# A modulation vector of layer 1 moved in front of the out-projection, and more of the shared gate and up placed between two routers

### What does this kernel compute?

```python
for li in range(DEPTH):                      # 2 layers
    m = jnp.split(silu(c) @ w_ada[li] + b_ada[li], 6)     # six modulation vectors, for each group its own c
    h = rmsnorm(y, g_pre_mix[li]) * (1 + m[1]) + m[0]
    ...                                      # attention heads, concatenated in cat
    y = y + m[2] * rmsnorm(cat @ w_out[li], g_post_mix[li])
    h = rmsnorm(y, g_pre_ffn[li]) * (1 + m[4]) + m[3]
    s = sigmoid(h @ w_router[li])            # then top 4 groups of experts, top 8 experts
    ...
    hid = silu(h @ w_gate) * (h @ w_up)      # per expert, D=1024 to 256
    routed = (hid * gates) @ w_down
    shared = (silu(h @ ws_gate) * (h @ ws_up)) @ ws_down
    y = y + m[5] * rmsnorm(routed + shared, g_post_ffn[li])
```

### What does the change do?

Layer 1's vector 5 (the gate on the experts' output) is computed before its out-projection, in bank 7, as layer 0 already does with a vector of its own; the two blocks of its weights stand ahead of the out-projection's blocks in the static list. Nothing follows the out-projection any more in layer 1. Between router 0 and group 1's transposes layer 1 now runs four eighths of group 0's shared gate and up instead of one; one eighth follows router 1 as before, and the remaining three (before: six) follow `scores`. Layer 0 keeps its order.

```diff
-BEFORE_OUT = (1, 0)
-AFTER_OUT = ((1, 1), (1, 5))
+BEFORE_OUT = ((1, 0), (1, 5))
+AFTER_OUT = ((1, 1), None)
+WITH_FIRST_ROUTER = (1, 4)
...
     for vector in IN_SCORES[layer]:
         out += halves(vector)
-    if layer == 0:
-        out += halves(BEFORE_OUT)
+    out += halves(BEFORE_OUT[layer])
...
-                if l == 0:
-                    modulate(BEFORE_OUT, 7)
+                modulate(BEFORE_OUT[l], 7)
                 out_projection(0, {4: spread_first})
                 out_projection(1, {0: lambda: spread_next(3), 3: lambda: spread_next(4)})
...
                 transpose_rows(0, 0, "t (p j) -> t j p")
-                modulate(AFTER_OUT[l], 5)
+                if AFTER_OUT[l]:
+                    modulate(AFTER_OUT[l], 5)
                 pe.wait_ge(router_in, 32 * (l + 1))
                 router(0)
                 wsg = use_block(pe, l, ("shared_gu",)).rearrange("p (g j n) -> p g j n", g=2, j=KT)
-                shared_gate_up(0, range(1))
+                shared_gate_up(0, range(WITH_FIRST_ROUTER[l]))
                 pe.wait_ge(h_ready, NG * (2 * l + 1) + 2)
                 transpose_rows(1, 0, "t (p j) -> t j p")
...
                 router(1)
-                shared_gate_up(0, range(1, 2))
+                shared_gate_up(0, range(WITH_FIRST_ROUTER[l], WITH_FIRST_ROUTER[l] + 1))
                 scores()
-                shared_gate_up(0, range(2, KT))
+                shared_gate_up(0, range(WITH_FIRST_ROUTER[l] + 1, KT))
                 pe.wait_ge(bcast, BCAST * (4 * l + 4))
                 shared_gate_up(1, range(1))
                 ranks()
...
                 low_weights(l, "out", 0)
-                if l == 0:
-                    finish_vector(7)
+                finish_vector(7)
                 low_weights(l, "out", 1)
...
-                finish_vector(5)
+                if AFTER_OUT[l]:
+                    finish_vector(5)
                 rows_out(3 * l + 2, 1)
```

### What does the profiler show before the change?

The page is one execution under the profiler, slowest core; times in us unless marked ns, Lnnn a source line. Parts: engine busy times, 40 slices in busy tenths (PEclk is TensorE's granted clock), DMA queues, the critical chain, the costliest instruction groups (busy, mean ns, idle before and its releaser), DMA issues.

```text
span 1317.3 us, 25757 instructions
## 1 busy us (share of the span) xinstructions
PE 1149.4 (87%) x10158; PEld 719.0 (55%) x10158; DVE 434.9 (33%) x1188; ACT 300.6 (23%) x562; POOL 62.8 (5%) x85
## 2 busy tenths in 40 slices
PE   6998999999887787878899989999988888887977
PEld 4776756655454453534457876565554454453533
DVE  0644664222212212212246385622212212212213
ACT  1523542211111111101144365211111111111102
POOL 0230000000000000000032101000000000000000
PEclk9998999999899999989899999999989889988989
DMA  9789678999999999999995955899999999999995
GB/s 365 266 317 406 260 320 323 422 420 413 420 421 422 421 422 422 422 422 422 420 403 200 342 193 226 352 409 421 414 420 421 422 421 422 421 422 422 422 420 216
DMA packets 86328, 497.80 MB, mean 378 GB/s; under 512 B 7728, under 2 KB 7728, under 8 KB 36336
## 3 DMA queue, kind: packets, MB, share of 16 engines
q1 hardware_dynamic: 84416, 491.48, 91.3%
q0 software_dynamic: 1840, 5.31, 1.0%
HBM read 494.14 MB, written 2.62 MB: 377 GB/s over the span
## 4 chain that ended last, share of the span: by engine, by line
PE 47%; DMA 44%; ACT 3%; SPq 2%; issue 1%; DVE 1%; DVEq 0%; POOL 0%; POOLq 0%; ACTq 0%
DMA weights<-in_w_up 39%; PE PS L1055 20%; PE PS L810 8%; PE PS L1099 4%; DMA weights<-in_w_in 3%; PE PS L895 3%; PE PS L1021 3%; PE PS L972 2%; PE PS L1037 2%; DMA weights<-in_w_ada 2%; PE PS L832 1%; PE PS L1014 1%; SPq L454 1%; ACT x_parts L1300 1%; ACT weights_split L1189 1%
## 5 line engine op out<-in xcount | busy, mean ns | idle before, releaser
L1055 PE MATMUL PS<-weights,gathered 128*32 128x256 f32 (+1 forms) x5248 | 405.3, 418 | 124.2 <-DMA weights<-in_w_up 87.2
L1055 PEld LDWEIGHTS PS<-weights,gathered 128*32 128x32 f32 (+1 forms) x5248 | 229.2, 126 | 316.1 <-DMA weights<-in_w_up 104.4
L1099 PE MATMUL PS<-weights,hiddenT 128*32 128x512 f32 (+1 forms) x1312 | 184.0, 599 | 1.9 <-ACT hiddenT L1352 0.9
L1836 DVE SCALAR_TENSOR_TENSOR hidden<-PS,slot_gate,silu 128x256 f32<-128x256 f32 x50 | 24.2, 483 | 481.2 <-ACT silu L1334 481.2
L1334 ACT ACTIVATE silu<-PS 128x256 f32<-128x256 f32 x50 | 19.3, 385 | 506.1 <-PE PS L1055 506.1
L1021 PE MATMUL PS<-pick_rows,x_parts 128*128 128x384 f32 (+2 forms) x616 | 114.7, 335 | 0.0
L1355 ACT ACTIVATE y_hi<-PS 128x512 fp32r<-128x512 f32 x100 | 59.7, 597 | 222.6 <-PE PS L1099 222.6
L1021 PEld LDWEIGHTS PS<-pick_rows,x_parts 128*128 128x128 f32 x616 | 98.6, 188 | 20.3 <-issue 20.3
L1099 PEld LDWEIGHTS PS<-weights,hiddenT 128*32 128x32 f32 (+1 forms) x1312 | 50.5, 116 | 96.4 <-issue 90.3
L1850 DVE TENSOR_TENSOR y_lo<-PS,y_hi 128x512 fp32r<-128x512 f32 x100 | 69.2, 692 | 88.1 <-ACT y_hi L1355 88.1
L810 PE MATMUL PS<-weights_split,hT_high 128*128 128x512 f32 x320 | 77.7, 398 | 2.7 <-ACT hT_high L1170 2.6
(11 more groups left out here) (281 smaller groups left out, 1021.7 us busy)
## 6 DMA issues: line engine op xcount, KB each, us to landing
weights<-in_w_gate SPq DMA_DIRECT2D x128, 1024.0 KB, 13.3
weights<-in_w_up SPq DMA_DIRECT2D x128, 1024.0 KB, 15.2
weights<-in_w_down SPq DMA_DIRECT2D x128, 1024.0 KB, 15.2
weights<-in_w_ada SPq DMA_DIRECT2D x24, 2048.0 KB, 14.2
weights<-in_w_in SPq DMA_DIRECT2D x9, 2048.0 KB, 11.2
weights<-in_w_out SPq DMA_DIRECT2D x4, 2048.0 KB, 17.1
weights<-in_w_in SPq DMA_DIRECT2D x2, 1024.0 KB, 24.2
weights<-in_ws_gate SPq DMA_DIRECT2D x2, 1024.0 KB, 4.7
```

The lines of the kernel that those rows point to most:

```text
L1055: last = mm(PS[a:z, 4, half * F:(half + 1) * F], xgT[:, (b + 1) % 3, j, a:z], w[e][:, half, j, :], start=j == 0, stop=j == KT - 1, tile_po ...
L1099: last = mm(PS[a:z, bank, :], hidT[:, j, a:z], w[e][:, j, n * HALF:(n + 1) * HALF], start=j == 0, stop=j == FT - 1, tile_position=(0, a), ...
```

### How long did it take before?

| what | value |
|---|---|
| time, median of 3 runs | 1318.55 us (1317.74 to 1319.06) |
| profiled execution: time, span | 1319.08 us, 1317.3 us |
| TensorE busy | 1149.4 us (87%) |
| DMA queue q1, share of 16 engines | 91.3% |
| all DMA, mean over the span | 378 GB/s |
| chain that ended last | PE 47%, DMA 44%, ACT 3% |
| layer 1, vector 5: its 64 matmuls, between group 0's transposes and its router | 808.01 to 811.67 us |
| layer 1, one eighth of a group's shared gate and up (2 matmuls, all at 128x512) | about 0.90 us (14 of them took 6.28 us) |
| layer 1, first matmul of the first visit to the experts | 838.18 us |
| layer 1, load of expert 4's gate, issued by the sync engine | 843.28 us |
| DMA, 780 to 790 us and 835 to 840 us | 0 and 423 GB/s |
| DMA, each stretch of 10 us from 860 to 900 us | 415 to 421 GB/s |

### What was predicted before the run?

A TensorE, VectorE and ScalarE chain bounds the kernel where the change acts, the expert weight stream from the second visit on; 1318.6 + 2.1 = 1320.7 us, range 1318.9 to 1322.2 us.

### What happened to the run time?

The kernel needs nearly the same time, 0.45% more.

The changed kernel took 1324.33 us (median of 20 runs, 1320.49 to 1335.15) beside 1318.78 us for the kernel before (median of 20 runs, 1316.99 to 1322.52). The ratio is 1.0045, with a 95% interval of 1.0033 to 1.0056: by the ratio slower by 5.9 us, 4.4 to 7.4 us (the two medians lie 5.6 us apart). The profiled execution has a span of 1322.9 us (before: 1317.3 us).

A forecast was written before the change was run, and what follows sets the result against it.

The forecast's parts named there:

- The vector in front of the out-projection costs 2.1 us: Layer 1, before the out-projection: 3.66 us of modulation added, partly hidden by the wait for ScalarE's split; the rest moves 2.1 us.
- Three more eighths fit in front of the wait for group 1's norm: Behind router 0, layer 1: without the modulation, 2.7 us more gate and up fit before TensorE's wait, ending 2.1 us later.
- The filler behind the scores shrinks into a wait of 2.7 us: Behind layer 1's scores: filler falls from 6.28 to about 3.6 us, TensorE idles 2.7 us for VectorE's mask, ranks no sooner.
- Everything behind the first visit moves with it: Expert weight stream: DMA engines run dry before the first visit frees a slot, so its delay moves stream and end.
- The other side: DMA stream sets the end: 2 MB of shared weights (5 us) come off, less 2.1 us: 1315.7 us; 0.07 for over 0.2% faster.
- the first expert loads would finish some 5 us earlier: Loads before the first visit: without shared weights in front they finish some 5 us earlier, into a longer pause.

### Why was the prediction wrong?

The prediction was 1320.7 us, 2.1 us slower, in a range of 1318.9 to 1322.2 us. The kernel took 1324.33 us, 5.9 us slower (4.4 to 7.4 us by the interval). The direction and the cost of the vector's place were right; the cost of the four eighths, put at nothing, and that of the clock were missing.

**Main cause.** Of the 5.9 us, 4.5 us are shown: TensorE reached the first visit to the experts that much later (842.71 instead of 838.18 us), and the stream of expert weights, which waits for that visit, moved with it. The 4.5 us are three terms: 2.0 us because the vector's 3.66 us of matmuls now stand in front of the out-projection (with the vector moved and only one eighth of gate and up behind router 0, the first visit was 1.98 us late); 0.9 us because the four eighths follow a router that starts late, and run past the moment at which group 1's norm is ready (with the wait before router 0 filled by idle matmuls, the scores were 0.92 us later than before, counted from group 0's transposes); and 1.6 us because TensorE ran at its lower clock behind that late router (with the filler, the scores came 1.59 us sooner). The split of the last two terms holds for this stretch alone: the filler took the 1.6 us off here, but the clock then fell further on, and the time stayed 1.0044 of before.

**The vector in front of the out-projection costs 2.1 us.** Right. Layer 0, which had the same order already, was read as the model, and the loss was 2.03 us at the transposes behind the out-projection.

**Three more eighths fit in front of the wait for group 1's norm.** This is the step that failed: the prediction put the three more eighths of the shared gate and up, placed behind router 0, at nothing. It assumed that, without the vector, router 0 could start as soon as group 0's rows were transposed. But the vector had filled another gap than the one looked at: VectorE copies these rows out only behind group 1's residual. Router 0 therefore waited 2.48 us and started 3.63 us after group 0's transposes did, where it had been 4.67 us: 3.66 us of work taken out brought it forward by 1.0 us. That and the 0.33 us of slack before group 1's transposes could not hold 2.7 us of added work. With the wait before router 0 filled by idle matmuls and the clock at full speed these transposes started 9.04 us after group 0's instead of 8.01 us, and in the changed kernel 10.65 us after them. The VectorE timeline of the kernel before had the copy at 809.74 us, 1.7 us past the end of the transposes, with its end at 810.42 us, and the prediction did not use it.

**The clock.** The prediction had no term for it. The trace had a granted clock of 0.62 of full speed from 812 to 816 us, behind waits of 0.91 and 2.48 us; router 0 took 3.29 us instead of 1.96 us. With the vector moved and only one eighth behind router 0 the router took 3.41 us, and yet group 1's transposes came 8.08 us after group 0's (before: 8.01 us): but for 0.1 us the fall was absorbed by the time in which TensorE would else have waited for group 1's norm. With four eighths TensorE came last there, and the fall counted in full.

**The filler behind the scores shrinks into a wait of 2.7 us.** Right: 2.49 us, and the ranks came no sooner after the scores (6.45 us in both kernels). In the kernel before with four eighths alone, this wait cost something after all: the 14 matmuls behind it took 7.97 us instead of 6.28 us.

**Everything behind the first visit moves with it.** Right: the load that waits for the first visit's gate was issued 4.54 us later and the fourth pair's gates 4.57 us later. The other side, that 2 MB of shared weights off the busy stretch would make the kernel faster, did not come about: they were loaded from 780.27 us (before: 804.24 us), and the DMA engines only paused longer before the first visit freed a slot (DMA share 0.37 instead of 1.01 from 830 to 840 us). That the first expert loads would finish some 5 us earlier held only in part: the last gate among them went out with the delay of the rest, at 838.17 instead of 833.63 us.

**What stays open.** From the first visit to the first output store the profiled execution of the changed kernel took 475.10 us and the one before 474.00 us; a second execution of the changed kernel took 474.34 us. So it is not shown that the 1.1 us that the first of them adds to the 4.5 us belong to the change, and the interval of the times (4.4 to 7.4 us) just holds 4.5 us. The rest, up to 5.9 us, has no cause shown. What decides in which stretch the clock falls was not found either: with both waits of 2.5 us filled by idle matmuls, it fell in the first visit instead, and the time was 1.0041 of before.

### What carries over to other kernels?

Before work is taken out of a gap, ask what else ends in that gap: a wait that the profile does not show, since work covers it, appears at full length once the work is gone (here 2.48 us). Filler in front of a wait is free only up to the wait's length as it will be after the change, and one of 0.33 us holds next to none. A lower clock behind a wait cost next to nothing here while TensorE had time to spare before its next wait (with one eighth), and counted in full once it had none (with four), so a rearrangement that makes TensorE the last to arrive should be priced with it.

### What did the runs show of the hardware?

The same matmuls took up to 1.7 times as long when the lower clock fell on them, less where it covered only a part of the group: 16 router matmuls 3.29 us instead of 1.96 us, 14 of the shared gate and up 7.97 us instead of 6.28 us, 16 of the first visit's down product 5.23 us instead of 3.65 us. Each fall cost 1.6 to 1.7 us of TensorE's time.

Where the fall came was not fixed by the length of the last wait. It came behind 2.48 us in the changed kernel, but there not behind 2.49 us some 19 us later. With the first wait filled it came behind the second and once more in the first visit, and with both filled behind three waits of 1.2 us in sum. The Trainium skill ("TensorE: Matmul & The Clock Gate", Part 1, "What's actually happening") says that the monitor behind the clock runs on its own rhythm, which does not start with the kernel, so that the place of a change of clock shifts from run to run. Two traces of the changed kernel show little of that: the fall came behind router 0's wait in both, though the shares differ (the router took 3.29 us and the four eighths 3.97 us in one, 2.97 and 4.30 us in the other). Whether that rhythm is why the fall moved when idle matmuls filled a wait is not shown.
